# Column sums of four norms: eight reductions on TensorE in place of a running sum on VectorE

### What is the reference?

```python
# first block, after the pool mixer and again after the attention mixer
h = layer_norm(DN_ALPHA * h + y, ln_g[l], ln_b[l])     # y = (...) @ w_out
#   mu = mean(x); var = mean((x - mu)**2); (x - mu) * rsqrt(var + eps) * g + b
# third block
x = x + gt1 * mixer_merge(...)                         # ends in y @ w_out
h2 = rmsnorm_3(x, norm2_w) * (1 + sc2) + sh2           # x * rsqrt(mean(x*x) + eps) * w
x = x + gt2 * conv_ffn(h2, ...)                        # ends in (gelu(u) * v) @ w_down
return rmsnorm_3(x, final_norm_w)
```

### What was edited?

In residual_norm (used twice), in the output projection of the third block's mixer and in its last projection, VectorE's additions into the running sum and their semaphores are taken out. TensorE instead accumulates eight matmuls with mean_d in PSUM, one for each tile: the one of tile m - 1 is issued behind the projection of tile m, and the one of tile 7 after all projections. The bank for the sum is taken at tile 1 instead of after the last one. In the two root-mean-square norms ScalarE writes each square to one of two alternating tiles and waits for the reduction of two tiles earlier instead of for VectorE's addition.

```diff
@@ -668,7 +668,7 @@
             sq, st = tiles(sq0, 2), tiles(sq0 + 2, 2)
             n_w = 1 + KT - begun if begun else KT * per_out
             t_mod = w0 + n_w
-            rest_done, z_added = sem(name + "rest_done"), sem(name + "z_added")
+            rest_done = sem(name + "rest_done")
 
             def tiles_used(m):
                 return w0 + (1 + max(0, m + 1 - begun) if begun else (m + 1) * per_out)
@@ -687,6 +687,10 @@
 
             @block.tensor
             def _(pe):
+                def mean(m):
+                    pe.wait_ge(z_done, m + 1)
+                    return nc.tensor.matmul(psum[:, 4], mean_d, z[:, m], start=(m == 0), stop=(m == KT - 1))
+
                 for m in range(KT):
                     if m < begun:
                         if m == 0:
@@ -702,11 +706,11 @@
                         for part in range(per_out):
                             tile_columns(pe, w0 + m * per_out + part, m % 4, a_hi, a_lo, part * KT,
                                          per_out * KT, a_sem if m == 0 else None)
-                bank_take(pe, 4)
-                pe.wait_ge(z_added, 1)
-                nc.tensor.matmul(psum[:, 4], mean_d, st[:, 1], start=True, stop=False)
-                pe.wait_ge(z_done, KT)
-                nc.tensor.matmul(psum[:, 4], mean_d, z[:, KT - 1], start=False, stop=True).then_inc(mean_done, 1)
+                    if m == 1:
+                        bank_take(pe, 4)
+                    if m >= 1:
+                        mean(m - 1)
+                mean(KT - 1).then_inc(mean_done, 1)
                 bank_take(pe, 5)
                 pe.wait_ge(c_in, 1)
                 for k in range(KT):
@@ -731,11 +735,6 @@
                         nc.vector.scalar_tensor_tensor(z[:, m], resid[:, m], ALPHA, psum[:, m % 4],
                                                        ALU.mult, ALU.add).then_inc(bk_free[m % 4], 1)
                     dve.drain().then_inc(z_done, 1)
-                    if 1 <= m < KT - 1:
-                        nc.vector.tensor_tensor(st[:, 1], st[:, 1] if m > 1 else z[:, 0], z[:, m], ALU.add)
-                        dve.drain()
-                    if m == KT - 2:
-                        dve.sem_inc(z_added, 1)
                 dve.wait_ge(mean_done, 1)
                 for k in range(KT):
                     nc.vector.tensor_tensor(z[:, k], z[:, k], psum[:, 4], ALU.subtract).then_inc(centred, 1)
@@ -2789,7 +2788,6 @@
             c_hi_in, c_lo_in = sem("t_c_hi"), sem("t_c_lo")
             mg_raw, mg_hi_in, mg_lo_in = sem("t_mg_raw"), sem("t_mg_hi"), sem("t_mg_lo")
             x_done, sq_done, sum_done = sem("t_x_done"), sem("t_sq_done"), sem("t_sum_done")
-            sq_added, o_added = sem("t_sq_added"), sem("t_o_added")
             root2, scaled2 = sem("t_root2"), sem("t_scaled2")
             h_hi_in, h_lo_in = sem("t_h_hi"), sem("t_h_lo")
             grids_zero, u_in, u_used = sem("t_grids_zero"), sem("t_u_in"), sem("t_u_used")
@@ -2999,13 +2997,17 @@
                 for m in range(2, KT):
                     tile_columns(pe, B0 + m, m % 4, c_hi, c_lo)
 
+                def sum_x(m):
+                    if m == 0:
+                        bank_take(pe, 7)
+                    pe.wait_ge(sq_done, m + 1)
+                    nc.tensor.matmul(psum[:, 7], mean_d, sq2[:, m % 2], start=(m == 0),
+                                     stop=(m == KT - 1)).then_inc(sum_done, 1)
                 for m in range(KT):
                     tile_columns(pe, O0 + m, m % 4, m_hi, m_lo, lo_sem=mg_lo_in if m == 0 else None)
-                bank_take(pe, 7)
-                pe.wait_ge(sq_added, KT - 2)
-                nc.tensor.matmul(psum[:, 7], mean_d, st2[:, 1], start=True, stop=False)
-                pe.wait_ge(sq_done, KT)
-                nc.tensor.matmul(psum[:, 7], mean_d, sq2[:, (KT - 1) % 2], start=False, stop=True).then_inc(sum_done, 1)
+                    if m >= 1:
+                        sum_x(m - 1)
+                sum_x(KT - 1)
 
             @block.vector
             def _(dve):
@@ -3032,10 +3034,6 @@
                     nc.vector.scalar_tensor_tensor(x[:, m], psum[:, m % 4], mod[:, 16 + m, 0:1], x[:, m],
                                                    ALU.mult, ALU.add).then_inc(bk_free[m % 4], 1)
                     dve.drain().then_inc(x_done, 1)
-                    if m >= 2:
-                        dve.wait_ge(sq_done, m)
-                        nc.vector.tensor_tensor(st2[:, 1], st2[:, 1], sq2[:, (m - 1) % 2], ALU.add)
-                        dve.drain().then_inc(sq_added, 1)
                 dve.wait_ge(root2, 1)
 
                 def low2(k):
@@ -3060,12 +3058,12 @@
                     high_of(act, B0 + m + NHI)
                 for m in range(KT):
                     act.wait_ge(x_done, m + 1)
-                    if m >= 3:
-                        act.wait_ge(sq_added, m - 2)
-                    nc.scalar.activation(sq2[:, m % 2] if m else st2[:, 1], x[:, m], ACT.Square).then_inc(sq_done, 1)
+                    if m >= 2:
+                        act.wait_ge(sum_done, m - 1)
+                    nc.scalar.activation(sq2[:, m % 2], x[:, m], ACT.Square).then_inc(sq_done, 1)
                     high_of(act, O0 + m + NHI)
                 nc.scalar.activation(scratch[:, 0:1], ccol("eps"), ACT.Ln)
-                act.wait_ge(sum_done, 1)
+                act.wait_ge(sum_done, KT)
                 nc.scalar.activation(st2[:, 0], psum[:, 7], ACT.Ln, bias=ccol("eps"))
                 act.drain()
                 nc.scalar.activation(psum[:, 7], st2[:, 0], ACT.Exp, scale=-0.5).then_inc(root2, 1)
@@ -3179,6 +3177,12 @@
 
             @block.tensor
             def _(pe):
+                def sum_x(m):
+                    if m == 0:
+                        bank_take(pe, 7)
+                    pe.wait_ge(o_sq, m + 1)
+                    nc.tensor.matmul(psum[:, 7], mean_d, sq3[:, m % 2], start=(m == 0),
+                                     stop=(m == KT - 1)).then_inc(o_sum, 1)
                 for m in range(KT):
                     bank_take(pe, m % 4)
                     for k in range(FT):
@@ -3193,11 +3197,9 @@
                                      k == 0, k == FT - 1)
                         if i % KT == KT - 1:
                             last.then_inc(w_used, 1)
-                bank_take(pe, 7)
-                pe.wait_ge(o_added, KT - 2)
-                nc.tensor.matmul(psum[:, 7], mean_d, st3[:, 1], start=True, stop=False)
-                pe.wait_ge(o_sq, KT)
-                nc.tensor.matmul(psum[:, 7], mean_d, sq3[:, (KT - 1) % 2], start=False, stop=True).then_inc(o_sum, 1)
+                    if m >= 1:
+                        sum_x(m - 1)
+                sum_x(KT - 1)
 
             @block.vector
             def _(dve):
@@ -3206,10 +3208,6 @@
                     nc.vector.scalar_tensor_tensor(x[:, m], psum[:, m % 4], mod[:, 40 + m, 0:1], x[:, m],
                                                    ALU.mult, ALU.add).then_inc(bk_free[m % 4], 1)
                     dve.drain().then_inc(o_done, 1)
-                    if m >= 2:
-                        dve.wait_ge(o_sq, m)
-                        nc.vector.tensor_tensor(st3[:, 1], st3[:, 1], sq3[:, (m - 1) % 2], ALU.add)
-                        dve.drain().then_inc(o_added, 1)
                 dve.wait_ge(o_root, 1)
                 dve.wait_ge(o_sq, KT + 1)
                 for m in range(5):
@@ -3222,13 +3220,13 @@
                     high_of(act, D0 + m)
                 for m in range(KT):
                     act.wait_ge(o_done, m + 1)
-                    if m >= 3:
-                        act.wait_ge(o_added, m - 2)
-                    nc.scalar.activation(sq3[:, m % 2] if m else st3[:, 1], x[:, m], ACT.Square).then_inc(o_sq, 1)
+                    if m >= 2:
+                        act.wait_ge(o_sum, m - 1)
+                    nc.scalar.activation(sq3[:, m % 2], x[:, m], ACT.Square).then_inc(o_sq, 1)
                     nc.scalar.activation(x[:, m], x[:, m], ACT.Copy, scale=pcol("final_w", m))
                 nc.scalar.activation(scratch[:, 0:1], ccol("eps"), ACT.Ln)
                 act.drain().then_inc(o_sq, 1)
-                act.wait_ge(o_sum, 1)
+                act.wait_ge(o_sum, KT)
                 nc.scalar.activation(st3[:, 0], psum[:, 7], ACT.Ln, bias=ccol("eps"))
                 act.drain()
                 nc.scalar.activation(st3[:, 1], st3[:, 0], ACT.Exp, scale=-0.5).then_inc(o_root, 1)
```

### What did one profiled run look like?

The page is one execution under the profiler, slowest core; times in us unless marked ns, Lnnn a source line. Parts: engine busy times, 40 slices in busy tenths (PEclk is TensorE's granted clock), DMA queues, the critical chain, the costliest instruction groups (busy, mean ns, idle before and its releaser), DMA issues. The chain is left out here.

```text
span 3443.2 us, 40593 instructions
## 1 busy us (share of the span) xinstructions
PE 3240.0 (94%) x14940; PEld 2506.5 (73%) x14940; DVE 1636.5 (48%) x2782; ACT 1047.5 (30%) x1995; POOL 1538.8 (45%) x875
## 2 busy tenths in 40 slices
PE   8999999999998999998999999998999898989998
PEld 7886997777764766666688878774555687768886
DVE  4752004344342055555402334424888799647741
ACT  2111113333325143443410112464666300321111
POOL 6664563433423333332266656640001265556664
PEclk9999999999999899999999999999999999999999
DMA  4223221111215123322223223321111122222221
GB/s 160 98 99 120 91 93 55 62 61 62 63 66 172 52 77 111 126 88 101 104 98 117 93 79 104 111 66 49 50 49 50 50 98 86 73 74 98 96 95 61
DMA packets 84630, 297.70 MB, mean 86 GB/s; under 512 B 9457, under 2 KB 10993, under 8 KB 84306
## 3 DMA queue, kind: packets, MB, share of 16 engines
q1 hardware_dynamic: 80496, 286.86, 24.7%
q10 hardware_dynamic: 3250, 5.77, 0.6%
q0 software_dynamic: 688, 2.49, 0.2%
HBM read 289.84 MB, written 2.10 MB: 85 GB/s over the span
## 5 line engine op out<-in xcount | busy, mean ns | idle before, releaser
L609 PE MATMUL psum<-arena_r,arena_r 128*128 128x512 f32 (+2 forms) x3120 | 1233.2, 395 | 44.5 <-DVEq L3049 13.2
L599 POOL TENSOR_SCALAR arena_r<-ring 128x1024 fp32r<-128x1024 f32 x431 | 463.6, 1076 | 1763.9 <-PE psum L611 1269.0
L610 PE MATMUL psum<-arena_r,arena_r 128*128 128x512 f32 (+2 forms) x3120 | 1210.1, 388 | 0.0
L611 PE MATMUL psum<-arena_r,ring_r 128*128 128x512 f32 (+1 forms) x3088 | 1198.8, 388 | 0.0
L601 POOL TENSOR_TENSOR ring_r<-ring,arena_r 128x1024 fp32r<-128x1024 f32 x431 | 1065.0, 2471 | 64.7 <-issue 10.0
L609 PEld LDWEIGHTS psum<-arena_r,arena_r 128*128 128x128 f32 x3120 | 595.7, 191 | 182.8 <-issue 43.5
L610 PEld LDWEIGHTS psum<-arena_r,arena_r 128*128 128x128 f32 x3120 | 596.3, 191 | 117.7 <-issue 4.1
L611 PEld LDWEIGHTS psum<-arena_r,ring_r 128*128 128x128 f32 x3088 | 585.9, 190 | 119.6
L2410 PE MATMUL psum<-arena,ring 128*128 128x512 f32 x512 | 235.4, 604 | 13.5 <-ACT arena L2499 13.4
L1201 DVE SCALAR_TENSOR_TENSOR arena<-arena,con,psum 128x512 f32<-128x512 f32 x64 | 47.8, 747 | 408.8 <-PE psum L1131 408.8
L2410 PEld LDWEIGHTS psum<-arena,ring 128*128 128x128 f32 x512 | 94.9, 194 | 113.5 <-issue 113.5
(11 more groups left out here) (399 smaller groups left out, 4101.8 us busy)
## 6 DMA issues: line engine op xcount, KB each, us to landing
ring<-in_weights SPq DMA_DIRECT2D x535, 512.0 KB, 3.3
arena<-arena ACTq DMA_DIRECT2D x20, 128.0 KB, 3.5
arena<-in_x_t SPq DMA_DIRECT2D x8, 256.0 KB, 5.0
out_t<-arena SPq DMA_DIRECT2D x8, 256.0 KB, 2.2
arena<-in_w_ck POOLq DMA_DIRECT2D x1, 1024.0 KB, 8.6
arena<-in_w_cv POOLq DMA_DIRECT2D x1, 1024.0 KB, 10.8
arena<-in_ln_bc ACTq DMA_DIRECT2D x1, 1024.0 KB
arena<-in_ctx_t ACTq DMA_DIRECT2D x1, 1024.0 KB, 7.5
```

The source lines that it names most:

```text
L599: nc.gpsimd.tensor_scalar(hi_part(t), src, 1.0, 1.0, ALU.mult, ALU.mult)
L609: nc.tensor.matmul(out, w_hi, a_hi, start=start, stop=False)
L610: nc.tensor.matmul(out, w_hi, a_lo, start=False, stop=False)
L611: return nc.tensor.matmul(out, w_lo, a_hi, start=False, stop=stop)
```

### How long did it take before?

| | before |
|---|---|
| median of 3 executions | 3445.59 us (3444.95 to 3446.52) |
| profiled execution: its time, its span | 3444.95 us, 3443.2 us |
| TensorE busy, and granted clock over the span | 3240.0 us (94%), 0.972 |
| VectorE busy | 1636.5 us (48%) |
| ScalarE busy | 1047.5 us (30%) |
| GpSimd busy | 1538.8 us (45%) |
| DMA engines' mean share (queue of the weights) | 24.7% |

### What did the forecast say?

The prediction took TensorE to bound all four places: 24 more reductions at 0.87 us, 20.9 us, less 2.2 us at the tails, put 18.7 us on 3445.6, giving 3464.3. It predicted 3464 us, range 3459 to 3468.

### What happened to the run time?

Run time went up by 0.72%.

| | before | after |
|---|---|---|
| median of 4 timed executions of each | 3445.27 us | 3466.3 us (3464.8 to 3476.1) |
| ratio over all executions, 95% interval | | 1.0072 [1.0058, 1.0086], so 24.8 us [20.0, 29.6] |
| 28 executions of the changed kernel, profiled ones with them | | 3461.0 to 3476.2 us, mean 3469.9 |
| mean granted clock: 65 executions of the kernel before on the chips of the experiments; these 28 | 0.9718 | 0.9700 |
| profiled execution: time, span | 3444.95, 3443.2 us | 3470.33, 3468.6 us |

The account below looks back on a forecast made before the run.

Parts of the forecast that it names:

- TensorE bounds the places, so VectorE's relief is worth nothing: All four changed places: TensorE busy without a gap, or 128.5 of 131 us; work taken from VectorE there frees nothing.
- The rival: Reductions fall where TensorE would wait for weights or their split: free, only 2.2 us of tails, 3443.4 us; no own chance.
- 0.87 us for a reduction, 20.9 us for 24: Six more reductions in each of four places, each adding 0.87 us between projections, 20.9 us in all on the path.
- The tails give back 1.1 us in each of two places: Root-mean-square places only: the last reduction starts right behind the Square, 1.1 us sooner, twice 2.2 us.
- The sum of the places is the sum of the kernel: Whole kernel: 20.9 us of reductions less 2.2 us of tails, 18.7 us, added to 3445.6 with no term for elsewhere.

### Why was the prediction too low?

The main cause of the loss is the one that was forecast: 24 more float32 reductions on an engine that had no idle time to take them. Matched matmul by matmul, each group of six cost 5.30 to 5.36 us, 0.89 us a reduction, wherever the clock was the same in both traces; with those six reductions narrowed from 512 to 64 columns, in a kernel that so leaves out most of the sums, and nothing else moved, a group cost 1.60 us. What the four places (two layer norms, two root-mean-square norms) cost is 5.36 + 5.30 + 4.35 + 5.30 = 20.3 us, tails included. The kernel became 24.8 us slower, with an interval from 20.0 to 29.6, and a second run of it gave 22.4 us. The forecast was 18.7 us more and a time of 3459 to 3468 us; the median of the four timed executions, 3466.3, lies in it, the mean of all 28, 3469.9, above it. Of the 6.1 us between 18.7 and 24.8, 0.5 are the price of the reductions, 1.1 the tails, and 4.5 lie outside the places.

- **TensorE bounds the places, so VectorE's relief is worth nothing.** Right. In windows of 78.6 and 123 us TensorE stayed busy without a gap after the change, and 16.4 us less of VectorE's work shortened no place. The rival, that the reductions would fall into idle time, is ruled out.
- **0.87 us for a reduction, 20.9 us for 24.** Right, a little low: 0.88 to 0.89 us, 21.4 us.
- **The tails give back 1.1 us in each of two places.** Half right, and 1.1 us of the miss. The first gave 0.99 us, the last 0.06. The last reduction did start 1.16 us sooner behind the projection. But the next step, ScalarE's Ln of the sum, was not ready sooner, since ScalarE had a Square, a Copy, a table load of 1.28 us and a dummy Ln to do in line. With the table load moved ahead of the last tile, Ln started 3.11 us behind the projection instead of 4.11. The prediction counted the chain to the reduction and did not follow the engine that consumes it: before the change that engine had waited only 0.90 and 0.17 us for the sum. The Trainium skill, "ScalarE: Activation LUTs", section "What ACT_TABLE_LOAD costs", gives about 1283 ns for a table load; the rows of this case agree with 1.28 us.
- **The sum of the places is the sum of the kernel.** This is the step that failed: the sum put everything outside the four places at nothing. Of the first trace's 25.4 us, 6.3 lie in none of the places, and 6.9 of the second's 26.0 (in both the second layer norm cost 4.13 us instead of 5.30, as a stretch of half clock there fell away). Both traces have stretches near 1380 us in which TensorE ran at the lower of its two clock levels: about the same 150 matmuls took 34 and 36 us at a mean granted clock of 0.90 and 0.86, and 31 us at full clock in the kernel with the two layer norms alone changed, whose program is the same up to there, with the same wait of 1.82 us ahead of the matmul in question. That the clock falls differently in equal executions is shown by the kernel before itself: a second profiled execution of it was 5.55 us longer, with 203.3 us at half clock against 193.0 us. The Trainium skill, "TensorE: Matmul & The Clock Gate", section "What's actually happening", says that the number of slow matmuls varies from run to run of the same kernel, since the window in which the hardware samples activity runs freely and does not start with the kernel. The two traces agree in that the time at half clock varied; that the sampling is why, no run here shows.
- **A surplus that stays in the mean.** Chance alone hardly explains it: the changed kernel's executions average 3469.9 and 3467.7 us in its two runs, 23 to 25 us over before against 20.3 us of its own work. The granted clock, which each execution has to three places, goes with it. It averaged 0.9700 over the 28 executions, against 0.9718 over 65 executions of the kernel before; that is some 13 us more at half clock, worth at most half of it, 6.7 us, by an estimate. At the same granted clock nearly all of the surplus is gone: at 0.971 nine executions of the changed kernel average 3466.5 us and thirteen of the kernel before 3446.5, 20.0 us apart; at 0.972 two average 3464.8 and 43 average 3444.6, 20.2 us apart. Over all 17 that have a counterpart, 0.970 to 0.973, the distance is 20.8 us. The other eleven had 0.968 or 0.969, which the kernel before never had, and average 3473.9 us. In the traces the additional half clock stands in the sparse stretches between 1040 and 1700 us; three traces of kernels with all four places at full width have it near 1380 us, and no other trace has. So the surplus is, but for some half a microsecond, time that goes with the lower clock. No run changed the clock alone, and why it should fall oftener is open.
- **One part stays open.** Taken by parts, the first layer norm alone cost 3.8 us (own work 5.36), the second alone 10.3 us in the mean (5.30), both together 10.3 us (10.66), and the two root-mean-square norms together 10.2 us (9.65). The first alone had a higher granted clock than the kernel before, 0.9726 against 0.9717. With the second alone, some 3.4 us more than its own work remain at equal granted clock (8.7 against 5.30), and no trace shows where.

### What carries over to other kernels?

Moving a sum from an idle engine to the matmul engine costs its full streaming time when that engine is the bound: multiply the start-to-start price of one such matmul in the same kernel by their number, and expect no refund. For a refund at the tail, follow the chain through the engine that consumes the result, with its table loads; a producer that is ready sooner is worth only what the consumer can use. The consumer's idle time ahead of the result in the trace before is a good first estimate: 0.90 and 0.17 us here, of which 0.99 and 0.06 came back. Where stretches of small, waiting matmuls exist anywhere behind the change, allow some microseconds on either side for the clock, and time many executions: a pair of traces of the same kernel here differed by 5.55 us. Comparing executions with the same mean granted clock takes most of that out: 43 executions of the kernel before at 0.972 lay within 3.7 us, all 65 within 10.3.

### What did the runs show of the hardware?

- A float32 reduction of 128x512 between float32r products costs 0.87 to 0.89 us from start to start, about four of those products of 0.226 us. One of 64 columns still costs 0.23 to 0.27 us, twice what its share of the columns would be (0.11 us).
- Equal instructions with equal waits ran at either clock level in different executions. In two profiled executions, with spans of 3443.2 and 3448.8 us, the same kernel spent 193.0 and 203.3 us at half clock, for 5.55 us of time.
- Within the 28 executions of the changed kernel, time goes with the granted clock: four at 0.968 took 3474.5 to 3476.2 us, two at 0.972 took 3464.8 and 3464.9 us.
